# A diffusion-transformer layer: load order, filler order in attention, and the second-norm stage rearranged

**Profile.** The page is one execution under the profiler, slowest core; times in us unless marked ns, Lnnn a source line. Parts: engine busy times, 40 slices in busy tenths (PEclk is TensorE's granted clock), DMA queues, the critical chain, the costliest instruction groups (busy, mean ns, idle before and its releaser), DMA issues.

```text
span 1588.1 us, 30704 instructions; the slowest of 8 cores (1564.0 to 1588.1 us)
## 1 busy us (share of the span) xinstructions
PE 1381.0 (87%) x9578; PEld 577.2 (36%) x9744; DVE 902.4 (57%) x1497; ACT 833.3 (52%) x1108; POOL 47.8 (3%) x105
## 2 busy tenths in 40 slices
PE   0467889998897888888999999976999999999997
PEld 0354223232332222322234444432444444444443
DVE  0458898988886988868874333654311212123443
ACT  1585899888986998959972222434211111111111
POOL 0000000000000000000000000111000000000000
PEclk9989999999999999999999999987888999999999
DMA  9930000002222000004022540354243432212222
GB/s 167 287 73 1 7 8 2 2 2 54 55 55 54 2 28 28 2 13 82 2 48 47 100 98 3 107 160 132 66 80 58 77 67 38 43 54 80 107 106 80
DMA packets 20465, 98.27 MB, mean 62 GB/s; under 512 B 3153, under 2 KB 3282, under 8 KB 15442
## 3 DMA queue, kind: packets, MB, share of 16 engines
q0 software_dynamic: 5328, 47.19, 16.6%
q1 hardware_dynamic: 14978, 49.11, 9.1%
HBM read 126.70 MB, written 16.78 MB: 90 GB/s over the span
## 4 chain that ended last, share of the span: by engine, by line
PE 63%; ACT 17%; issue 9%; DVE 8%; DMA 2%; ACTq 0%; SPq 0%; POOL 0%; DVEq 0%; POOLq 0%
PE PS L392 51%; ACT SB L447 15%; PE PS L398 11%; DVE SB L451 5%; DMA SB<-x 2%; ACT SB L481 2%; PE PS L426 1%; DVE SB L488 1%; DVE SB L467 1%; DVE SB L482 1%; ACTq L283 0%; DVE SB L491 0%; SPq L291 0%; DVEq L283 0%; POOLq L283 0%
## 5 line engine op out<-in xcount | busy, mean ns | idle before, releaser
L392 PE MATMUL PS<-SB 128*128 128x512 bf16 x3906 | 968.4, 391 | 37.7 <-DVE SB L451 13.5
L447 ACT ACTIVATE SB<-PS 128x1024 bf16<-128x1024 f32 (+1 forms) x705 | 620.7, 967 | 325.6 <-PE PS L392 273.9
L392 PEld LDWEIGHTS PS<-SB 128*128 128x128 bf16 x4072 | 392.9, 99 | 639.6 <-issue 301.5
L398 PE MATMUL PS<-SB 64*64 64x512 bf16 (+4 forms) x5236 | 422.0, 373 | 68.6 <-ACT SB L447 54.6
L451 DVE TENSOR_TENSOR SB<-SB 128x1024 bf16<-128x1024 bf16 (+5 forms) x659 | 432.7, 684 | 82.9 <-ACT SB L447 61.7
L451 DVE TENSOR_TENSOR SB<-PS,SB 128x512 f32<-128x512 f32 (+3 forms) x262 | 172.5, 673 | 390.8 <-PE PS L392 349.2
L398 PEld LDWEIGHTS PS<-SB 64*64 64x64 bf16 (+1 forms) x5236 | 154.1, 105 | 250.7 <-issue 233.0
L447 ACT ACTIVATE SB<-SB 128x8 f32<-128x8 f32 (+3 forms) x177 | 107.6, 616 | 215.1 <-DVE SB L451 160.4
L426 PE MATMUL PS<-SB 128*128 128x128 bf16 x436 | 41.1, 242 | 92.0 <-DVE SB L465 45.1
L447 ACT ACTIVATE SB<-PS,SB 128x512 f32<-128x512 f32 x64 | 44.1, 689 | 139.5 <-PE PS L392 134.5
L488 DVE RECIPROCAL SB<-SB 128x128 f32<-128x128 f32 x128 | 112.1, 918 | 0.9
(11 more groups left out here) (19 smaller groups left out, 55.3 us busy)
## 6 DMA issues: line engine op xcount, KB each, us to landing
SB<-x SPq DMA_DIRECT2D x32, 512.0 KB, 9.3
SB<-w_ada POOLq DMA_DIRECT2D x12, 1024.0 KB, 9.7
SB<-w_gu POOLq DMA_DIRECT2D x11, 1024.0 KB, 8.7
SB<-w_mix POOLq DMA_DIRECT2D x6, 1792.0 KB, 15.0
x_scratch<-SB SPq DMA_DIRECT2D x16, 512.0 KB, 3.1
SB<-x_scratch SPq DMA_DIRECT2D x16, 512.0 KB, 3.2
out<-SB SPq DMA_DIRECT2D x16, 512.0 KB, 2.6
SB<-w_dn POOLq DMA_DIRECT2D x2, 2048.0 KB, 15.3
```

The source lines that it names most:

```text
L392: return K.op("pe", lambda h: h.matmul(out.ap, lhsT=lhsT.ap, rhs=rhs.ap, start=start, stop=stop), reads=[lhsT, rhs], writes=[out], cost=ma ...
L398: ins = h.matmul(o_.ap, lhsT=l_.ap, rhs=r_.ap, start=st_, stop=sp_)
L447: return K.op("act", lambda h: h.activation(out=out.ap, in_=in_.ap, func=func, **kw), reads=reads, writes=writes, cost=ecost("act", in_), ...
```

**Starting point.**

| | before |
|---|---|
| median of 3 runs | 1589.41 us (1589.05 to 1590.41) |
| the profiled execution | 1589.65 us; span of its slowest core 1588.1 us |
| cores of the profiled execution | 1564.0 to 1588.1 us, granted clock 0.957 to 0.974 |
| TensorE matmul, DVE, ScalarE busy | 1381.0, 902.4, 833.3 us |
| first key/value matmul | 66 us |
| merge stage as unbroken matmuls | 828 to 1017 us |
| output projection and second norm | 1017 to 1131 us |
| FFN | 1131 us to the end |
| DVE product of 128x512 with PSUM, mean | 673 ns |

**Reference program.**

```python
h_x = modulate(rms_norm(x, g_norm_mix), sh_m, sc_m)      # shifts, scales and gates: silu(c) @ w_ada + b_ada
qx, kx, vx, fx, glx = split_in_proj(h_x @ w_in)          # 16 query heads, 4 key/value heads of 64
qx = apply_rope(rms_norm(qx, g_q)); kx = apply_rope(rms_norm(kx, g_k))
attn_x = softmax(qx @ [kc, kx]^T / 8) @ [vc, vx]         # 2048 queries, 2304 keys
y = real(fft2(fx over positions, group channels))        # 4 groups of 128 channels
mix = (sigmoid(g1) * (attn_x @ w_ap) + sigmoid(g2) * (y @ w_fp)) @ w_o
x = x + gt_m * mix
x = x + gt_f * swiglu(modulate(rms_norm(x, g_norm_ffn), sh_f, sc_f), w_gate_up, w_down)
return rms_norm(x, g_final)
```

**Modification.**

- A load's `after` tiles order the load behind the last writer of the tile, but the load is no longer recorded as a reader of it, so later writers of that tile don't wait for the load.
- The first modulation weight load waits for the third x tile; the other weights follow it in the same queue. The query weights and the first tables are issued at the last step of four tiles.
- The second head half of block 0's queries moves from the prefix into the attention groups (forced by step 68).
- The late modulation weights have two buffers in place of one, and their groups are spread between the query groups of blocks 2 and 3, with no forced step of their own; query block 3 may run from block 1, the merge from block 2. RATE goes from 1.6 to 1.7.
- The Fourier tables and the even/odd scratch get other places in SBUF.
- E1: two projection scratch tiles, three normalised tiles, `rstd` on ScalarE (Ln, Exp) in place of GpSimd, the scaled copy alternating between DVE and ScalarE, transposes two tiles behind, and the modulation once per four tiles over 512 columns.

```diff
 def dma(...):
-        self._edges(n, reads, writes)
+        self._edges(n, list(reads) + list(after), writes)
         self._record(n, reads, writes)
...
-        ada_load(ada_slots[i], (0, 1)[ada_seq[i][0]], ada_seq[i][1])
+        ada_load(ada_slots[i], (0, 1)[ada_seq[i][0]], ada_seq[i][1], after=[xr[2]] if i == 0 else [])
...
-    ada_bufs = [attnTs[2]]
+    ada_bufs = [sb(191.5 * KB, BF16, (8, 512)), sb(45.5 * KB, BF16, (8, 512))]
...
-    def Q_groups(qb):
+    def Q_groups(qb, minqb):
         for hf in range(2):
             for tl in range(4):
-                if qb == 2:
-                    add_group(1, 10, late_ada.pop(0), 286)
-                    add_group(1, 0, ada_prefetch, 286)
-                add_group(max(qb - 1, 0), 9, lambda t=qb * 4 + tl, hf=hf: Qhalf(t, hf), 144 * qb - 2)
+                add_group(minqb, 9, lambda t=qb * 4 + tl, hf=hf: Qhalf(t, hf), 144 * qb - 2)
+                if minqb == 1 and hf * 4 + tl in ((3, 5, 7) if qb == 2 else (1, 3, 5, 6, 7)):
+                    add_group(1, 10, late_ada.pop(0), N2)
+                    add_group(1, 0, ada_prefetch, N2)
...
-    N0, N1 = 144 + 16, 432
+    N0, N2 = 296, 10000
+    for t in range(4):
+        add_group(0, 9, lambda t=t: Qhalf(t, 1), 68)
...
     for fg in range(4):
-        add_group(2, 6, lambda fg=fg: dft_ch(fg), N1)
+        add_group(2, 6, lambda fg=fg: dft_ch(fg), N2)
     for fg in range(4):
-        add_group(2, 18, lambda fg=fg: dft_pos(fg), N1)
+        add_group(2, 18, lambda fg=fg: dft_pos(fg), 446)
...
-                add_group(tb + 3, 8 if part < 3 else 4, ...
+                add_group(tb + 2, 8 if part < 3 else 4, ...
...
-    RATE = 1.6
+    RATE = 1.7
...
-        if t0 == 8:
+        if t0 == 12:
             load_tabq(0)
             load_tabq(1)
             for i in range(2):
-                loadw(Wq[i], ..., after=[xr[1]])
+                loadw(Wq[i], ..., after=[xr[3]])
...
-    for t in range(4):
-        Qhalf(t, 1)
...
-    tmpf = sb(109.5 * KB, F32, (1024,))
-    xne = [sb((113.5 + 2 * i) * KB, BF16, (1024,)) for i in range(2)]
+    tmpf = [sb(o * KB, F32, (1024,)) for o in (109.5, 129.5)]
+    xne = [sb(o * KB, BF16, (1024,)) for o in (113.5, 115.5, 127.5)]
...  (E1a)
-        rstd(st_v(c0 + 1), st_v(c0))
-        xn = xne[t % 2]
-        act(xn, xb, AF.Copy, scale=st_v(c0 + 1))
+        rstd_act(st_v(c0 + 1), st_v(c0))
+        xn = xne[t % 3]
+        if t % 2:
+            ts("dve", xn, xb, st_v(c0 + 1), ALU.mult)
+        else:
+            act(xn, xb, AF.Copy, scale=st_v(c0 + 1))
...  (E1b)
+        if tl < 3:
+            return
         for k in range(8):
-            ts("dve", hv(k), hv(k), ...)
+            ts("dve", mt_v(tb, k), mt_v(tb, k), ...)
...
-    for t in range(NT + 1):
+    for t in range(NT + 2):
         if t < NT:
             E1a(t)
-        if t:
-            E1b(t - 1)
+        if t >= 2:
+            E1b(t - 2)
```

More of the change, by code:

```diff
@@ L129, in op, with dma @@
         return n
-    def dma(self, qname, pool, out_ap, in_ap, reads=(), writes=(), is_output=False, nbytes=0):
+    def dma(self, qname, pool, out_ap, in_ap, reads=(), writes=(), is_output=False, nbytes=0, after=()):
         n = _Node(len(self.nodes), qname, "dma", None, 900.0 if qname == "pool" else 100.0)
@@ L494, in load @@
     def load(dst, src_ap, q="sp", after=()):
-        return K.dma(q, q, dst.ap, src_ap, reads=list(after), writes=[dst], nbytes=(dst.hi - dst.lo) * 128)
+        return K.dma(q, q, dst.ap, src_ap, after=after, writes=[dst], nbytes=(dst.hi - dst.lo) * 128)
     def spill(dst, src):
@@ L503, in loadw @@
     def loadw(dst, src_ap, after=()):
-        return K.dma("pool", "pool", dst.ap, src_ap, reads=list(after), writes=[dst], nbytes=fsz(dst) * 128 * 4)
+        return K.dma("pool", "pool", dst.ap, src_ap, after=after, writes=[dst], nbytes=fsz(dst) * 128 * 4)
     def store(dst_ap, src, is_output=True):
@@ L567, in build, with ada_load @@
     Wq = [sb((175.5 + 8 * i) * KB, BF16, (8, 512)) for i in range(2)]
-    def ada_load(s_, v, hf):
-        loadw(s_, wada_d[v * 2 + hf].rearrange("p (k n) -> p k n", k=8))
+    def ada_load(s_, v, hf, after=()):
+        loadw(s_, wada_d[v * 2 + hf].rearrange("p (k n) -> p k n", k=8), after=after)
     def ada_cols(s_, vi, hf, b):
@@ L763, in build @@
     fb = sb(143.5 * KB, F32, (2048,))
-    eo = sb(135.5 * KB, F32, (2, 1024))
+    eo = sb(203.5 * KB, F32, (1024,))
     FA = sb(159.5 * KB, BF16, (4, 4, 512))
@@ L784, in F_blk @@
             return
-        ev = sub(eo, eo.ap[:, 0, :])
-        od = sub(eo, eo.ap[:, 1, :])
+        ev = eo
+        od = rng(fb, fb.ap[:, 0:1024], 0, 1024, 4)
         L = 40
         tt("dve", sub(ev, ev.ap[:, 1:1024]), sub(fb, fb.ap[:, 1:1024]), rev(fb, 2047, 1023), ALU.add, late=L)
-        tt("dve", sub(od, od.ap[:, 1:1024]), sub(fb, fb.ap[:, 1:1024]), rev(fb, 2047, 1023), ALU.subtract, late=L)
         far = lambda a: rng(FA, FA.ap[:, fg, a, :], (fg * 4 + a) * 512, (fg * 4 + a + 1) * 512, 2)
@@ L793, in F_blk @@
         tt("dve", sub(far(1), FA.ap[:, fg, 1, 0:1]), f0, f1, ALU.subtract, late=L)
+        tt("dve", sub(od, od.ap[:, 1:1024]), sub(fb, fb.ap[:, 1:1024]), rev(fb, 2047, 1023), ALU.subtract, late=L)
         tt("dve", sub(far(0), FA.ap[:, fg, 0, 1:512]), sub(ev, ev.ap[:, 1:512]), rev(ev, 1023, 511), ALU.add, late=L)
@@ L804, in dft_load @@
     def dft_load():
[L805 to L808, removed]
+        tabs = [sb(151.5 * KB, BF16, (2, 4, 512)), sb(191.5 * KB, BF16, (2, 4, 512))]
+        for i in (1, 0):
             for j in range(2):
-                load(rng(s_, s_.ap[:, j, :, :], j * 2048, j * 2048 + 2048, 2), dftl_d[i * 2 + j].rearrange("p (a b) -> p a b", a=4))
-        t1 = tabs[1].lo
+                load(rng(tabs[i], tabs[i].ap[:, j, :, :], j * 2048, j * 2048 + 2048, 2), dftl_d[i * 2 + j].rearrange("p (a b) -> p a b", a=4))
         DF["tab"] = lambda a, lt: rng(tabs[a // 2], tabs[a // 2].ap[:, a % 2, lt, :], (a % 2) * 2048 + lt * 512,
                                       (a % 2) * 2048 + lt * 512 + 512, 2)
-        DF["alt"] = sb(t1 + 8 * KB, BF16, (512,), 0, 1)
-        DF["altc"] = sb(t1 + 9 * KB, BF16, (2,))
-        DF["GX"] = sb(t1 + 10 * KB, BF16, (4, 128), 0, 1)
+        DF["alt"] = sb(189.5 * KB, BF16, (512,), 0, 1)
+        DF["altc"] = sb(cond.lo, BF16, (2,))
+        DF["GX"] = sb(190.5 * KB, BF16, (4, 128), 0, 1)
         load(DF["alt"], alt_d)
@@ L912, in build @@
     ada_todo = [((0, 1, 3, 4)[vi], hf) for vi in (2, 3) for hf in range(2)] + [(v, hf) for v in (2, 5) for hf in range(2)]
-    ada_bufs = [attnTs[2]]
-    ada_use = [None]
-    ada_ld = [0]
+    ada_bufs = [sb(191.5 * KB, BF16, (8, 512)), sb(45.5 * KB, BF16, (8, 512))]
+    ada_ld = [0, 0]
     def ada_prefetch():
-        if ada_ld[0] < len(ada_todo):
-            ada_use[0] = ada_bufs[-1]
-            ada_load(ada_use[0], *ada_todo[ada_ld[0]])
+        i = ada_ld[0]
+        if i < len(ada_todo):
+            ada_load(ada_bufs[i % 2], *ada_todo[i])
             ada_ld[0] += 1
     def ada_next():
-        return ada_use[0]
+        i = ada_ld[1]
+        ada_ld[1] += 1
+        return ada_bufs[i % 2]
     def ada_late_cols(vi, hf):
@@ L942, in ada_late_rows @@
             ts("dve", g_half, g_half, 0.5, ALU.mult)
-    def Q_groups(qb):
+    def Q_groups(qb, minqb):
         for hf in range(2):
             for tl in range(4):
-                if qb == 2:
-                    add_group(1, 10, late_ada.pop(0), 286)
-                    add_group(1, 0, ada_prefetch, 286)
-                add_group(max(qb - 1, 0), 9, lambda t=qb * 4 + tl, hf=hf: Qhalf(t, hf), 144 * qb - 2)
+                add_group(minqb, 9, lambda t=qb * 4 + tl, hf=hf: Qhalf(t, hf), 144 * qb - 2)
+                if minqb == 1 and hf * 4 + tl in ((3, 5, 7) if qb == 2 else (1, 3, 5, 6, 7)):
+                    add_group(1, 10, late_ada.pop(0), N2)
+                    add_group(1, 0, ada_prefetch, N2)
     late_ada = [lambda vi=vi, hf=hf: ada_late_cols(vi, hf) for vi in (2, 3) for hf in range(2)]
     late_ada += [lambda gt=gt, v=v, hf=hf: ada_late_rows(gt, v, hf) for gt, v in ((GTm, 2), (GTf, 5)) for hf in range(2)]
-    N0, N1 = 144 + 16, 432
+    N0, N2 = 296, 10000
+    for t in range(4):
+        add_group(0, 9, lambda t=t: Qhalf(t, 1), 68)
     add_group(0, 0, load_f, N0)
-    Q_groups(1)
+    add_group(0, 0, lambda: load_tabq(2), N0)
+    Q_groups(1, 0)
+    add_group(0, 0, lambda: load_tabq(3), N0)
     for fg in range(4):
@@ L959, in build @@
             add_group(0, 8, lambda fg=fg, tb=tb: F_blk(fg, tb), N0)
-    add_group(1, 0, lambda: load_tabq(2), N0)
     add_group(1, 0, ada_prefetch, N0)
[L962 to L965, removed]
+    add_group(1, 0, ada_prefetch, N0)
+    Q_groups(2, 1)
+    Q_groups(3, 1)
+    add_group(1, 0, dft_load, N2)
+    add_group(1, 0, lambda: mix_load(0), N2)
     for fg in range(4):
-        add_group(2, 6, lambda fg=fg: dft_ch(fg), N1)
+        add_group(2, 6, lambda fg=fg: dft_ch(fg), N2)
     for fg in range(4):
```

(20 more changed lines are left out.)

**Predicted.** The prediction saw three stages losing time to waits, with ScalarE pacing attention and a serial chain holding the projection. Its terms, 5 + 14 - 8 + 18 + 13 - 7 + 26 + 10, took 71 us off 1589: 1518 us, range 1488 to 1550.

**Effect.** Faster: a run takes 2.8% less time than it did.

The kernel after took 1549.41 us in the median of 4 runs, the kernel before 1589.91 us beside it. The ratio is 0.9716, with a 95% interval from 0.9655 to 0.9777: 40 us less.

What follows compares the result with a forecast made beforehand.

Steps and rivals of the forecast that it cites:

- A denser stage should spare some 10 of those 14 us: FFN start: six groups of 49 matmuls take 13.04 us instead of 10.74; a denser projection stage before them saves 10 us.
- The projection stage from 114 to 88 us, 26 us less: Output projection and second norm: third normalised tile, skew of two, ScalarE's rstd and wide modulations cut 114 us to about 88.
- slower case: DVE bounds attention, forced position transforms still burst, reloaded x tiles hold the projection stage: about 1600 us; slower given 0.04.
- The prefix 14 us shorter by moving four query halves, attention 8 us longer: Prefix and attention: four query halves leave the prefix, about 14 us less, and enter attention, about 8 us more.
- Four x tiles ahead of the weights, 5 us less: Start: norms and transposes run while weights come; bytes before the first key/value matmuls nearly the same, so only 5 us.
- Bursts in attention, 18 us back: Attention: spreading forced groups and double-buffering late modulation weights wins back 18 of 25 us lost in two ScalarE stretches.
- Some 60 merge matmuls moved, 13 us less: Merge: the higher rate moves some 60 matmuls of 0.22 us into attention, 13 us less there; attention takes 7 back.

**Why the prediction was right in direction and too large.**

The prediction said 1518 us, with a range from 1488 to 1550, and gave five gains: start and prefix, bursts in attention, matmuls moved out of the merge, the projection stage, the clock after it. The measured 1549 us lie at the edge of the range. Faster was right; the sizes were not.

**Main cause.** About 19 of the 40 us are the change's own: in a second comparison, where the kernel before showed no low clock (0.973 to 0.975 in the mean on every core), it took 1569.55 us and the kernel after 1550.78. In the profiles, 15.7 us of this lie in the projection, second norm and FFN (559.8 us on core 0 before, 544.1 after). Nearly all of it comes from two parts together: the new projection stage, and the bookkeeping by which a held-back load no longer counts as a reader of the tile that it waits for. With both put into the kernel before, and nothing else, the work behind attention took 14.4 us less, and the kernel 1558.52 us, 11.0 us less; attention was 3.4 us longer on its slowest core (677.9 us). The new stage alone took 1571.84 us, no gain, since its evictions waited 9.1 and 10.3 us for FFN weights that they never touch. The rest is small: attention begins 3.0 us earlier and is 0.9 us longer, and the merge is 1.5 us shorter.

The other 21 us stand beside the clock: in the first profile before, cores 2 to 7 were granted 0.81 from about 1100 to 1211 us (core 2 also from 1052 to 1074 us), between TensorE's levels of 1.2 and 2.4 GHz, and core 2 needed 760.6 us from the last attention matmul to the end; core 0, at full clock (2.4 GHz) from 1100 us on, needed 739.6.

The Trainium skill, "TensorE: Matmul & The Clock Gate", section "Seeing it yourself", names a peak-current limit at 13/16 of the full clock that takes a whole die. The value agrees with 0.81; the reach doesn't, as cores 0 and 1 stayed at 1.00 beside cores 2 and 3 of their die.

That the measured time lies in the range, 0.6 us inside its upper end, is luck: the forecast counted 61 us for the change's own work, which brought 19, and 10 us for the clock, beside which 21 stand.

Step by step:

- *"A denser stage should spare some 10 of those 14 us" of low clock at the start of the FFN.* This is neither shown nor ruled out. In the first comparison every run of the kernel before took 1589 us or more, and the kernel after had no core at 0.81 in that stretch in its profiled run at 1549 us. But the kernel before is free of it on its own cores 0 and 1, and took 1569 us in later runs on two chips, with the same sparse stage. The step that failed was to take 1589 us, the time of the slower cores, as the kernel's own, although two cores had ended 22 us earlier.
- *The projection stage from 114 to 88 us, 26 us less.* The mechanism was right in part, the size wrong: 15.7 us went. The forecast gave the gain to the third normalised tile, transposes two tiles behind, ScalarE's reciprocal root and wide modulations. These alone gave nothing (1571.84 us), until the held-back weight load was no longer a reader of the tile. The forecast named the serial chain of norm, transpose and modulation, but not that GpSimd's in-order queue stood 11.57 and 11.81 us at the two FFN weight loads with the next tile's reciprocal root behind them; TensorE waited 7.28 and 6.96 us, as core 0 of the kernel before shows:

```profile
1041.31 0.62 POOL L291 DMA_DIRECT2D SB<-w_gu  x1 [11.57 <-issue]
1044.33 1.01 PE L426 MATMUL PS<-SB 128*128 128x128 bf16 x8 [7.28 <-ACT SB L447]
...
1074.35 0.62 POOL L291 DMA_DIRECT2D SB<-w_gu  x1 [11.81 <-issue]
1077.38 1.01 PE L426 MATMUL PS<-SB 128*128 128x128 bf16 x8 [6.96 <-ACT SB L447]
```

  With the reciprocal root put back on GpSimd in the new kernel, these waits returned as 8.19 and 10.06 us, and the time was 1561.0 us. With ScalarE's reciprocal root alone in the old kernel it was 1575.2 us, 6 us more than without: the long waits went, and waits of 2 to 3.5 us came instead. And a new wait stands in the chain of the kernel after, 14.18 us for a reloaded x tile, at a DMA share of 0.78 in the window from 1040 to 1080 us where it had been 0.48, with the second FFN weight load issued at the same time; what it costs wasn't tried. The forecast's slower case had named this wait, but its sum left it out.
- *The prefix 14 us shorter by moving four query halves, attention 8 us longer.* This was wrong. The scheduler had already run those halves after the first attention steps: the first attention matmul stood at 152.6 us before, with query matmuls behind it. The move brought 3.5 us there. But filler is let into attention by a credit counted in atoms, the four halves now use 36 of them, and a merge group of 8 matmuls uses 8; with the move 40 more merge matmuls stay behind attention, at 0.216 us each 8.6 us. With the halves put back, the kernel took 1541.99 us, 7 to 9 us less than with the move.
- *Four x tiles ahead of the weights, 5 us less.* The first key/value matmul came 1.6 us later. The hold sits on one load only, and the scheduler issues whatever is ready first, as the timeline of the kernel after shows:

```profile
1.54 1.84 POOL L291 DMA_DIRECT2D SB<-w_ada  x3 [0.86 <-POOLq L298]
...
3.35 0.57 POOL L291 DMA_DIRECT2D SB<-w_kv  x1
...
36.99 0.53 POOL L291 DMA_DIRECT2D SB<-w_ada  x1 [33.07 <-DMA SB<-x]
...
62.66 1.29 DVE L475 SCALAR_TENSOR_TENSOR SB<-SB 128x512 f32<-128x512 f32 x2 [9.72 <-DMA SB<-rope_q]
```

  Four of the five weight loads went out at once, beside x as before; the held one came last. Then DVE, in order, waited 9.72 us for a query table that the first keys don't need, and the modulation vectors stood behind it.
- *Bursts in attention, 18 us back.* The two stretches in which ScalarE was idle most were filled in part, by 9.6 and 6.5 us of ScalarE time, and others opened (39.29 to 30.82 us busy in the window at 240). Attention is 675.4 us long against 674.5, so nothing came of it. What sets the pace of attention wasn't isolated; in the kernel with the new stage and bookkeeping alone it differed by 7 us between cores of one execution, beside a granted clock of 0.91 or 1.00 from 560 to 600 us.
- *Some 60 merge matmuls moved, 13 us less.* Only 7 moved, 1.5 us: 3192 matmuls follow the last attention matmul before, 3185 after. With the four query halves put back into the prefix 3145 follow it, 47 fewer than before: the halves cost 40 of them. That the higher rate moved the 47 wasn't isolated.

**What to carry to other kernels.**

When cores run the same program and some end 20 us earlier, read both groups' windows before a forecast: here half of the measured gain stood beside the clock of the slower cores. Before a stage is pipelined deeper, find out what the bookkeeping makes its writers wait for; the new projection stage was worth 11 us once a held-back load no longer counted as a reader, and nothing while it did. And in a stage pipelined in this way, small work that a chain needs, like a reciprocal root, is better kept off an engine whose in-order queue also issues large weight loads: here that was worth some 10 us, though in the old stage the same move cost 6. Last, matmuls that run without a break aren't all of one stage: count them before a stage is given credit.

**What the runs showed that was not expected.**

- A granted clock of 0.81 on six of eight cores of one execution while the two others, one die's cores 0 and 1, stood at 1.00 with the same program: 76 against 94 matmuls in 20 us.
- GpSimd's queue stands 11.6 to 12.9 us around a held w_gu load; part of it is the hold, and how much is the issue itself these runs don't separate.
- Table loads can come with an engine swap: with the reciprocal root on ScalarE, seven loads of 1.28 us fell between 1095 and 1125 us, where Ln and Exp meet the FFN's Silu; the faster kernel after has as many.
